# Which weight pieces an eight-core encoder block converts twice, and when it stores and converts them

### Which function is being tuned?

```python
D_MODEL = 1024; BATCH = 16; SEQ = 4096; D_FF = 2816
CHUNK = 64; Q_BLOCK = 128

def reference(x, c, w_ada, b_ada, w_in, ...):
    c_act = jax.nn.silu(c)
    mod = (c_act @ w_ada[l] + b_ada[l])[:, None, :]             # (B, 1, 6D)
    sh1, sc1, g1, sh2, sc2, g2 = jnp.split(mod, N_MOD, axis=-1)
    h = x * (1.0 + sc1) + sh1
    proj = h @ w_in[l]                                          # (B, S, N_IN)
    aq, af, ai, ag, bq, bk, bv, bf, gates = jnp.split(proj, splits, axis=-1)
    ya = hgrn2_mixer(aq, af, ai, ag, lower_bounds[l], hgrn_norm_w[l])   # gated linear recurrence, 4 heads of 128
    yb = forgetting_attention(bq, bk, bv, bf, fox_f_bias[l])            # causal attention with decay, 8 heads of 64
    gate_a, gate_b = jnp.split(jax.nn.sigmoid(gates), N_BRANCH, axis=-1)
    merged = gate_a * (ya @ w_branch_a[l]) + gate_b * (yb @ w_branch_b[l])
    x = layer_norm(ALPHA * x + (1.0 + g1) * (merged @ w_out[l]), ln1_w[l], ln1_b[l])
    h = x * (1.0 + sc2) + sh2
    ffn = (jax.nn.silu(h @ w_ffn_gate[l]) * (h @ w_ffn_up[l])) @ w_ffn_down[l]
    return layer_norm(ALPHA * x + (1.0 + g2) * ffn, ln2_w[l], ln2_b[l])
```

### Which lines change?

- 16 pieces (the last 5 of the gate weights, the last 5 of the up weights, 6 of the down weights) are read as float32 and cast in the first tile and again in the second. They are stored as bf16 in the second tile only, instead of in the first.
- Three more slots for weight pieces are made of memory that is idle early on: two halves of `h2T` (until the first tile's feed-forward input is written there) and a part of `Vt` (until the second tile's values).
- A cast was placed 6 units ahead of the piece's first use. It now goes 4, 6 or 8 units ahead by stage, and 8 for a piece that is read a second time.
- A store was placed one unit behind the piece's first use. It now goes right behind the cast, at the earliest 3 units ahead of the first use.
- In the first tile, the loads of the next tile's transposed input start 5 units later and those of `x` 2 units later; the load of the broadcast row `g1` goes 6 units earlier.

```diff
--- before.py
+++ after.py
@@ -17,6 +17,7 @@
 LN_EPS = 1e-5
 RMS_EPS = 1e-6
 NSLOT = 8
+NMORE = 3
 NSTG = 6
 NTMP = 5
 
@@ -29,7 +30,8 @@
 W_FU = 41
 W_FD = 52
 N_W = 64
-RAW_TWICE = frozenset()
+RAW_TWICE = frozenset(list(range(W_FG + 6, W_FU)) + list(range(W_FU + 6, W_FD)) + list(range(W_FD + 6, N_W)))
+AHEAD = {"first": 6, "proj": 6, "merge": 4, "out": 4, "ffn0": 6, "ffn1": 4, "down0": 6, "down1": 8, "again": 8}
 TURN = 1
 WITH_V = 10
 
@@ -211,11 +213,11 @@
             side += [(12, ("bcl", i, 0, "g1")), (12, ("bcl", i, 1, "ln1w"))]
             side += [(14 + 3 * s4, ("ldx", i, s4)) for s4 in range(4)]
         if not last:
-            side += [(1 + kc, ("ldxT", i + 1, kc)) for kc in range(8)]
+            side += [((1 if i else 6) + kc, ("ldxT", i + 1, kc)) for kc in range(8)]
             side += [(23, ("conv", i + 1, kc)) for kc in range(8)]
         if i == 0:
-            side += [(p, ("ada", 8 + k)) for k, p in enumerate((1, 4, 7, 16))] + [(p, ("adb", 8 + k)) for k, p in enumerate((3, 6, 8, 17))]
-            side += [(8, ("bcl", 0, 1, "ln1w")), (28, ("bcl", 0, 0, "g1"))] + [(10 + 3 * s4, ("ldx", 0, s4)) for s4 in range(4)]
+            side += [(p, ("ada", 8 + k)) for k, p in enumerate((1, 4, 7, 16))] + [(p, ("adb", 8 + k)) for k, p in enumerate((3, 6, 9, 17))]
+            side += [(8, ("bcl", 0, 1, "ln1w")), (22, ("bcl", 0, 0, "g1"))] + [(12 + 3 * s4, ("ldx", 0, s4)) for s4 in range(4)]
         m = [x for p, u in enumerate(m) for x in [u] + [unit for q, unit in side if q == p]]
         lim = m.index(("BB", i, 0, 0))
         if i == 0:
@@ -333,12 +335,29 @@
         self.ada = not isinstance(pid, int)
 
 
+def stage_of(pid):
+
+    if pid in (W_F, W_F + 1, W_BK, W_BK + 1):
+        return "first"
+    if pid < W_GA:
+        return "proj"
+    if pid < W_O:
+        return "merge"
+    if pid < W_FG:
+        return "out"
+    if pid < W_FD:
+        return "ffn0" if (pid - W_FG) % 11 < 6 else "ffn1"
+    return "down0" if pid < W_FD + 6 else "down1"
+
+
 def weave_loads(L):
 
     pieces = []
     uses = {}
     cur = {}
     caches = L.index(("G8", 2, "K", 0)) if ("G8", 2, "K", 0) in L else len(L)
+
+    until = [len(L)] * NSLOT + [L.index(u) if u in L else 0 for u in (("T1", 0, 0), ("T1", 0, 0), ("G8", 1, "V", 0),)]
     for n, u in enumerate(L):
         begin, end = first_piece(u)
         for pid in begin:
@@ -346,6 +365,7 @@
             times = 2 if pid in RAW_TWICE else 1
             uses[pid] = uses.get(pid, 0) + 1
             p = Piece(pid, not isinstance(pid, int) or uses[pid] <= times)
+            p.again = p.raw and not p.ada and uses[pid] > 1
             p.stores = p.raw and not p.ada and uses[pid] == times
             p.first = n
             cur[pid] = p
@@ -358,22 +378,22 @@
         at.setdefault(n, []).append(unit)
 
 
-    free = deque((s, 0) for s in range(NSLOT))
+    free = [(s, 0) for s in range(NSLOT + NMORE)]
     ring = [p for p in pieces if not p.ada]
     ends = deque(sorted(ring, key=lambda p: p.last))
     stage_free = deque((s, 0) for s in range(NSTG))
     open_stages = set(range(NSTG))
     raws = [p for p in pieces if p.raw]
     for p in ring:
-        if not free:
+        while not any(p.last < until[s] for s, n in free):
             e = ends.popleft()
             free.append((e.slot, e.last + 1))
-        p.slot, n = free.popleft()
+        p.slot, n = free.pop(min(k for k, f in enumerate(free) if p.last < until[f[0]]))
         assert n <= p.first, (p.pid, n, p.first)
         p.slot_from = n
         if p.raw:
 
-            p.cast_at = max(n, p.first - 6)
+            p.cast_at = max(n, p.first - AHEAD["again" if p.again else stage_of(p.pid)])
     done = deque()
     for p in raws:
         if p.first > caches - 8 and 0 in open_stages:
@@ -399,7 +419,7 @@
             ins.setdefault(p.cast_at, []).append(("cast", p))
     for p in ring:
         if p.stores:
-            ins.setdefault(p.first + 1, []).append(("store", p))
+            ins.setdefault(max(p.cast_at + 1, p.first - 3), []).append(("store", p))
         if not p.raw:
             ins.setdefault(p.slot_from, []).append(("load", p))
     rank = {"cast": 0, "store": 1, "load": 2}
@@ -464,7 +484,7 @@
     T = N.T
     tick = N.tick
     NTI = NSEQ * NT
-    slot_free = [[] for _ in range(NSLOT)]
+    slot_free = [[] for _ in range(NSLOT + NMORE)]
     stage_free = [[] for _ in range(NSTG)]
     pt_free = [[] for _ in range(8)]
     bc_free = [[], [], []]
@@ -585,6 +605,7 @@
             elif kind == "V":
                 u.stage = last_cast + [T["ada_pe"]] if i in (2, 4) else []
                 u.war = T.get(("PVlast", i - 1))
+                u.stage = u.stage + (slot_free[10] if i == 1 else [])
                 if i < NT:
                     u.one = tick("p_one")
                     T["one", i, n] = u.one
@@ -803,7 +824,7 @@
             u.pe = tick("pe")
             u.act = kc % 2 == 0
             u.done = tick("a_aff" if u.act else "v_aff")
-            u.war = T.get(("Fulast", i - 1))
+            u.war = [T["Fulast", i - 1]] if i else slot_free[8] + slot_free[9]
             give(u.b, u.done)
             T["h2", i, kc] = u.done
             T["T1pe", i] = u.pe
@@ -1059,8 +1080,13 @@
 
     DMAS = ["x%d" % k for k in range(4)] + ["%s%d" % (c, k) for c in "yz" for k in range(4)]
 
+    more = [v2(h2T[:, 0:4, :]), v2(h2T[:, 4:8, :]), Vt[:, 2080:4128]]
+
+    def slotv(s):
+        return ring[:, s, :] if s < NSLOT else more[s - NSLOT]
+
     def wview(p, k):
-        return v3(ring[:, p.slot, :], k)
+        return v3(slotv(p.slot), k)
 
     def tensor_program(e):
         pe = Waiter(e, sems)
@@ -1274,7 +1300,7 @@
                 p, = a
                 act.wait_ge(*p.landed)
                 act.wait_ge(*u.free)
-                e.copy(out=ring[:, p.slot, 1024:2048], in_=stg[p.stage][:, 1024:2048]).then_inc(sem(p.ready[1]), 1)
+                e.copy(out=slotv(p.slot)[:, 1024:2048], in_=stg[p.stage][:, 1024:2048]).then_inc(sem(p.ready[1]), 1)
             elif k == "conv" and u.act:
                 i, kc = a
                 s = i // NT
@@ -1344,7 +1370,7 @@
             elif k in ("T1", "T1b") and u.act:
                 i, kc = a
                 s = i // NT
-                act.wait_ge(u.pe, u.war, T["mod2"])
+                act.wait_ge(u.pe, T["mod2"], *u.war)
                 e.activation(out=h2T[:, kc, :], in_=ps[u.b][:, :], func=AF.Identity, scale=mod2[:, s, kc:kc + 1],
                              bias=mod2[:, s, 8 + kc:9 + kc]).then_inc(sem(u.done), 1)
             elif k == "Fg":
@@ -1407,7 +1433,7 @@
                 p, = a
                 dve.wait_ge(*p.landed)
                 dve.wait_ge(*u.free)
-                e.tensor_copy(out=ring[:, p.slot, 0:1024], in_=stg[p.stage][:, 0:1024]).then_inc(sem(p.ready[0]), 1)
+                e.tensor_copy(out=slotv(p.slot)[:, 0:1024], in_=stg[p.stage][:, 0:1024]).then_inc(sem(p.ready[0]), 1)
             elif k == "ada":
                 dve.wait_ge(u.pe, *u.tfree)
                 e.tensor_copy(out=block(u.t)[:, 0:256], in_=ps[u.b][:, 0:256]).then_inc(sem(u.cp), 1)
@@ -1534,7 +1560,7 @@
             elif k in ("T1", "T1b") and not u.act:
                 i, kc = a
                 s = i // NT
-                dve.wait_ge(u.pe, u.war, T["mod2"])
+                dve.wait_ge(u.pe, T["mod2"], *u.war)
                 e.tensor_scalar(out=h2T[:, kc, :], in0=ps[u.b][:, :], scalar1=mod2[:, s, kc:kc + 1], scalar2=mod2[:, s, 8 + kc:9 + kc],
                                 op0=ALU.mult, op1=ALU.add).then_inc(sem(u.done), 1)
             elif k == "aff2" and not u.pool:
@@ -1667,11 +1693,11 @@
                 if p.raw:
                     e.dma_start(out=stg[p.stage], in_=wada_d[p.pid[1]] if p.ada else wts_d[p.pid]).then_inc(sem(p.landed[0]), 16)
                 else:
-                    e.dma_start(out=ring[:, p.slot, :], in_=wts_s[p.pid]).then_inc(sem(p.ready[0]), 16)
+                    e.dma_start(out=slotv(p.slot), in_=wts_s[p.pid]).then_inc(sem(p.ready[0]), 16)
             elif k == "store":
                 p, = a
                 sp.wait_ge(*p.ready)
-                e.dma_start(out=wts_s[p.pid], in_=ring[:, p.slot, :]).then_inc(sem(p.stored), 16)
+                e.dma_start(out=wts_s[p.pid], in_=slotv(p.slot)).then_inc(sem(p.stored), 16)
             elif k == "ldxT":
                 i, kc = a
                 s, t = divmod(i, NT)
```

### What does the profiler show before the change?

One profiled execution on the slowest core, in us unless ns is written; L12 is line 12 of the kernel. 1 busy time (PEld: TensorE's weight loads), 2 busy tenths in 40 slices (PEclk: granted clock), 3 DMA queues, 4 the chain that ended last, 5 costly groups with the idle time before them and its releaser, 6 DMA issues.

```text
span 4560.0 us, 88887 instructions; the slowest of 8 cores (4539.1 to 4560.0 us)
## 1 busy us (share of the span) xinstructions
PE 4375.0 (96%) x30236; PEld 2082.8 (46%) x30236; DVE 2190.4 (48%) x3998; ACT 2455.7 (54%) x4084; POOL 851.7 (19%) x963
## 2 busy tenths in 40 slices
PE   7798999999999999999999999999999999999988
PEld 3343444444444444444444444444444444444443
DVE  4364645545354452542646464453635436345244
ACT  4344453554656658578424345355465674866831
POOL 2021121302112020130121213030221302103031
PEclk9899999999999999999999999999999999999999
DMA  9999846455363453633646463643636336363354
GB/s 315 298 304 311 247 125 206 132 153 180 120 209 107 153 172 103 208 108 103 217 151 214 139 204 126 185 167 119 224 115 203 121 118 207 112 190 117 103 167 143
DMA packets 212131, 786.29 MB, mean 172 GB/s; under 512 B 24122, under 2 KB 24242, under 8 KB 200436
## 3 DMA queue, kind: packets, MB, share of 16 engines
q1 hardware_dynamic: 202292, 748.82, 51.7%
q0 software_dynamic: 9408, 31.79, 1.8%
HBM read 713.40 MB, written 67.13 MB: 171 GB/s over the span
## 4 chain that ended last, share of the span: by engine, by line
PE 87%; DMA 6%; ACT 2%; issue 2%; DVE 2%; SPq 1%; POOL 1%; DVEq 0%; ACTq 0%; POOLq 0%
PE ps L1218 25%; PE ps L1227 13%; PE ps L1070 13%; PE ps L1128 9%; PE ps L1125 7%; PE ps L1250 7%; PE ps L1237 6%; PE ps L1192 4%; DMA ring<-wts_s 2%; DMA V<-wts 2%; ACT PT L1361 1%; PE ps L1208 1%; DMA wts_s<-ring 1%; SPq L1668 0%; PE ps L1141 0%
## 5 line engine op out<-in xcount | busy, mean ns | idle before, releaser
L1361 ACT ACTIVATE PT<-ps,nb 128x512 bf16<-128x512 f32 (+3 forms) x2304 | 1313.9, 655 | 440.2 <-PE ps L1237 436.2
L1218 PE MATMUL ps<-h2T,ring 128*128 128x512 bf16 x5632 | 1294.2, 381 | 18.1 <-ACT ring L1277 9.7
L1218 PEld LDWEIGHTS ps<-h2T,ring 128*128 128x128 bf16 x5632 | 526.5, 98 | 604.6 <-issue 41.0
L1227 PE MATMUL ps<-ring,G 128*128 128x512 bf16 x2816 | 647.2, 379 | 7.1 <-ACT ring L1277 6.6
L1546 DVE SCALAR_TENSOR_TENSOR TMP<-TMP,ps 128x512 f32<-128x512 f32 x352 | 242.1, 688 | 755.3 <-ACT TMP L1353 755.3
L1128 PE MATMUL ps<-hT,ring 128*128 128x512 bf16 x2048 | 478.7, 382 | 10.8 <-DVE TMP L1521 4.9
L1638 POOL TENSOR_SCALAR rstd<-mv 128x1 f32<-128x1 f32 x128 | 64.1, 500 | 2171.7 <-DVE mv L1533 2171.7
L1070 PE MATMUL ps<-hT,ring 128*128 128x512 bf16 x2048 | 455.4, 380 | 0.6 <-ACT ring L1277 0.4
L1250 PEld LDWEIGHTS ps<-V,PT 128*128 128x128 bf16 x8448 | 291.7, 97 | 231.0 <-issue 229.4
L1521 DVE TENSOR_TENSOR TMP<-ps,bc 128x512 f32<-128x512 f32 x256 | 174.4, 682 | 459.3 <-PE ps L1227 340.6
L1227 PEld LDWEIGHTS ps<-ring,G 128*128 128x128 bf16 x2816 | 260.3, 98 | 286.6 <-issue 9.5
(11 more groups left out here) (171 smaller groups left out, 4068.3 us busy)
## 6 DMA issues: line engine op xcount, KB each, us to landing
ring<-wts_s SPq DMA_DIRECT2D x960, 512.0 KB, 4.4
KT<-wts SPq DMA_DIRECT2D x32, 1024.0 KB, 19.2
V<-wts SPq DMA_DIRECT2D x32, 1024.0 KB, 19.7
wts_s<-ring SPq DMA_DIRECT2D x64, 512.0 KB, 20.1
xres<-x SPq DMA_DIRECT2D x64, 512.0 KB, 17.7
y<-xres POOLq DMA_DIRECT2D x60, 512.0 KB, 10.5
G<-xT SPq DMA_DIRECT2D x112, 256.0 KB, 10.0
bc<-modrow SPq DMA_DIRECT2D x32, 512.0 KB, 10.8
```

The lines of the kernel that those rows point to most:

```text
L1218: last = e.matmul(ps[u.b][:, :], lhsT=w[:, kc, (fc % 2) * 128:(fc % 2 + 1) * 128], rhs=h2T[:, kc, :], start=kc == 0, stop=kc == 7)
L1227: last = e.matmul(ps[u.b][:, :], lhsT=G[:, fc, s4 * 128:(s4 + 1) * 128], rhs=w[:, fc - 4 * g, :], start=fc == 0, stop=fc == 21)
L1361: e.activation(out=PT[:, sl + x, q0:512], in_=ps[b][:, q0:512], func=AF.Exp, bias=nb[:, kt, 2 * hp + x:2 * hp + x + 1]).then_inc(sem(u.e[x ...
```

### How fast was the old version?

| | |
|---|---|
| time, median of 3 | 4953.52 us (4554.93, 4953.52, 5315.12) |
| the profiled execution's own time | 4561.56 us |
| its span, slowest core | 4560.0 us |
| spans of the 8 cores | 4539.1 to 4560.0 us |
| mean granted TensorE clock | 0.989 to 0.991 |
| PE busy | 4375.0 us, 96% |
| VectorE, ScalarE, GpSimd busy | 48%, 54%, 19% |
| HBM read and written | 713.40 MB, 67.13 MB |

### What did the forecast say?

TensorE was taken to bound the kernel nearly everywhere, except the first 550 us, where the DMA engines are full. The sum was 4556 - 20 - 20 + 5, about 4521 us; predicted 4520 us, range 4480 to 4565.

### Did it help?

The kernel needs nearly the same time, 0.49% less.

| | before | after |
|---|---|---|
| time, median of 8 runs each | 4563.27 us | 4541.25 us |
| ratio, after to before | | 0.9951, 95% interval 0.9938 to 0.9964 |
| the profiled execution's own time | 4561.56 us | 4540.91 us |
| spans of the 8 cores | 4539.1 to 4560.0 us | 4510.8 to 4539.3 us |
| mean granted clock | 0.989 to 0.991 | 0.991 to 0.994 |

What follows compares the result with a forecast made beforehand.

Steps and rivals of the forecast that it cites:

- The stores that leave give 20 us: First tile's feed-forward: taking out 16 stores, 8.4 MB or 26 us of a full DMA system, was counted as 20 us.
- The extra slots, the earlier stores and the later input loads give 20 us more in the first projection and merge: First tile: weights run further ahead and can fill the DMA dip at 200 to 225 us; 20 us, part of it clock.
- The second tile costs 5 us, for matmuls behind a late cast: Second tile: the added reads, stores and 32 half casts fit; 5 us charged for matmuls waiting behind a late cast.
- The queue of SyncE could lose more than the bytes save: Strongest counter-case: stores ahead of loads, and casts holding up ScalarE evictions, delay both tiles' loads, giving 4580 us; no own chance.
- Nothing after the second tile changes: Rest of the kernel behind the second tile: no change, so no term in the sum.

### Why was the prediction right on the whole, and which step was not?

The prediction said 4520 us, 36 below its 4556, with a range of 4480 to 4565 us: little for a change of this extent, since nearly all of the kernel is bound by TensorE and only the first two tiles are touched. Measured were 4541.25 us against 4563.27 and a ratio of 0.9951 (0.9938 to 0.9964), a gain of 22 us. Of the 21 us between 4520 and 4541, 7 are the starting time and 14 the gain. The range holds 4563 us as well, no change at all, so the steps tell more than the place in it.

**Main cause.** The time comes from the feed-forward of the first tile. The DMA engines are full there and TensorE waits for float32 weights. The change takes 16 stores of 0.5 MB out of that stretch and pays them in the second tile, whose DMA engines had room (share 0.35 to 0.60). The stretch, from the end of the output projection with its normalisation to the last matmul of the down projection, falls from 188.2 to 170.4 us (median of 8 cores): TensorE's waits in it from 22.0 to 10.2 us, and its own work from 165.8 to 159.4 us, as the granted clock rises from 0.95 to 1.00. With every piece read once and all else as changed it takes 192.3 us, and the kernel keeps only 0.21% of its 0.49%. With 16 stores of no use put back in their places, which no slot waits for, it takes 189.8 us and the kernel is 0.32% slower than before. So it is the stores in the DMA queues, with their places in SyncE's order, and not the wait of a slot for its store.

**A condition of it.** That gain reaches the end only with the new places of the casts and input loads. With those put back and the second read kept, the ratio is 1.0002 (0.9989 to 1.0014): the feed-forward still wins 12 us (176.1 against 188.2), the stretch before it, from the kernel's start to the end of the output projection, wins nothing (292.5 against 290.9), and 10 us are given back in the second tile and the first half of the third (361.8 against 351.8). The parts do not add up by themselves: the second read is worth 11.3 us in the feed-forward alone and 21.9 us in company.

Point by point:

- *The stores that leave give 20 us.* Right in kind and nearly in size: 17.8 us from before to after, 21.9 us between the changed kernel with and without them. The reckoning by bytes, 8.4 MB at 325 GB/s, gave 26 us, and most of it turned out to be on the path. With fewer stores less time went to waits for casts, and so for float32 weights (17.4 to 5.9 us), and the rest of the gain is the clock. From 350 to 450 us the DMA share on one core was 0.98 to 1.01 with 305 to 331 GB/s, before, after, with every piece read once and with the stores of no use. The Trainium skill, in "DMA: Bandwidth & Descriptors", Specifications, gives about 358 GB/s as a core's share of the HBM; the trace stays a little below, and agrees that little more was to be had.
- *The extra slots, the earlier stores and the later input loads give 20 us more in the first projection and merge.* This is the step that failed, in its size and in its cause. The stretch from the kernel's start to the end of the output projection won 10.1 us between two profiles (290.9 to 280.8 us), and about 8 us if the three profiles of kernels that are the same up to there (280.8, 286.1 and 282.8 us) are averaged. Without the extra slots it takes 286.8 us and with late stores 285.8 us, within 1 us of the highest of these three. With casts and input loads put back, slots and early stores kept, it takes 292.5 us, as much as before. So slots and stores were given credit that they do not earn without the new places of casts and inputs. The DMA engines' idle part from 200 to 225 us was filled in large part (share 0.88 instead of 0.67), but from 175 to 225 us TensorE was busy for 35.5 us instead of 31.4. The chain of waits before held two stores of 23 us, and the prediction took the stores for the cause; after the change the chain still runs through stores from 169 to 256 us. What went away are two waits behind VectorE (from 150 us on, median of 8 cores). The first is for the last sums of the merge, 12.2 us before and 1.0 us after: casts of the output projection's weights stood ahead of three of these sums in VectorE's order, waiting for float32 weights, and now stand ahead of one. The second is for the output projection's first eviction, which needs the row g1: the row was issued at 216.5 us and now is at 199.7 on the slowest core, and TensorE's wait behind it, 4.9 to 9.7 us on the eight cores, is gone on six and 2.2 and 2.6 us on two. Against these 19 us stand 6 us more of waits for casts themselves. The prediction named neither the places of the casts nor this row, though the row's wait of 13 us stood in the chain right behind the stores:

```profile
216.47 13.15 DMA bc<-modrow
```

- *The second tile costs 5 us, for matmuls behind a late cast.* Right in size: the stretch from the end of the first tile's feed-forward to the end of the third tile's first half grew from 351.8 to 356.6 us. The kind of wait was another: TensorE waited for no cast there, but 3.2 us for bf16 pieces, where it had been 0.5 us (median of 8 cores). There was room, though VectorE and ScalarE were busy for 22 to 56% of the time and not for about half. The cost is that small only in company: 8.4 us with the second read alone, and 8 to 10 us with any one of slots, early stores or new places of casts and inputs taken back. That is where the slots and the early stores seem to do their work, though the effect of each alone on the time lies within its interval.
- *The queue of SyncE could lose more than the bytes save.* It did not, in the changed kernel. In the one with 16 stores of no use, it or the traffic did: 1.0032.
- *Nothing after the second tile changes.* Right within the spread: 3716.3 and 3718.3 us for the rest.

The sum thus came out as 8 to 10 + 18 - 5, 21 to 23 us, where 20 + 20 - 5 had been forecast.

What stays open: which of the moved casts and input loads makes which part of its share. They were put back together; the traces show the waits for the sums and for the g1 row by themselves, but no run moves one alone. Slots and early stores were taken back one at a time, never both. Nor was it tried to keep the stores' bytes and take only their places in SyncE's order away.

### What carries over to other kernels?

Where one stretch is bound by DMA and the next is not, look for traffic that may wait, and move it: here 8.4 MB of stores that cost 22 us in one tile and 5 us in the next, although the program as a whole then moves more bytes. Count the room in the stage that receives it as carefully as the gain in the stage that gives it, and expect that some placement of casts and loads is needed before the gain survives. A long transfer on the chain of waits tells what came last, not what will help: read the wait behind it, and who needs that tile first, before crediting the transfer's neighbours.

### What did the runs show that was not expected?

- Two parts of a change, each worth little by itself, made the gain together. The second read without the rest took 4557.35 and 4559.01 us, beside 4560.61 us for the fastest run before; the rest without the second read had a ratio of 0.9979, and all but the placement of casts and inputs 1.0002, against 0.9951 for the whole.
- 512 KB of stores are not absorbed by a DMA system that reads at the same time. In the full stretch, the 16 stores cost 21.9 us, 1.4 us each; 512 KB at the 325 GB/s of that stretch are 1.6 us.
- The cores of one execution differ by more than the change does in the first 290 us (284.0 to 297.3 us before). A comparison of the slowest core alone, which gained 1.1 us there against a median of 14 us core by core (10.1 us between the medians), would have told a wrong story.
